# Masks added by VectorE, readout pieces inside the last attention steps, an earlier shared expert, and gathers that skip pad slots

**Profile.** How to read it: one execution, slowest core, us unless ns; L and a number is a source line. 1 busy time by engine, 2 the same in 40 slices (tenths; PEclk the granted TensorE clock), 3 DMA queues, 4 the chain that set the end, 5 groups by cost and what they waited for, 6 DMA issues and landing times.

```text
span 1887.4 us, 27342 instructions
## 1 busy us (share of the span) xinstructions
PE 1782.4 (94%) x9193; PEld 1218.7 (65%) x9193; DVE 961.8 (51%) x1875; ACT 532.2 (28%) x1346; POOL 545.3 (29%) x678
## 2 busy tenths in 40 slices
PE   5899999999989999989999998989989999999997
PEld 2767777777656666657444444437767777777775
DVE  7744334333357888982212124774444445555554
ACT  2201111110145566651112223003323223323322
POOL 0197000000144546550000000012433454444452
PEclk8999999999989999999999998999999999999999
DMA  9315000000163320013112122088888898889740
GB/s 370 105 56 160 26 25 26 23 28 1 43 229 109 109 73 19 28 61 143 33 46 90 45 89 73 1 289 247 263 240 237 235 259 226 254 248 262 177 120 1
DMA packets 93603, 239.28 MB, mean 127 GB/s; under 512 B 14304, under 2 KB 44000, under 8 KB 88736
## 3 DMA queue, kind: packets, MB, share of 16 engines
q0 software_dynamic: 31408, 98.86, 20.3%
q1 hardware_dynamic: 48352, 132.37, 19.7%
q10 hardware_dynamic: 13712, 6.31, 1.2%
HBM read 174.03 MB, written 79.71 MB: 134 GB/s over the span
## 4 chain that ended last, share of the span: by engine, by line
PE 74%; DMA 11%; DVE 7%; issue 3%; ACT 2%; SPq 1%; POOLq 1%; POOL 1%; ACTq 0%; DVEq 0%
PE banks L1708 12%; PE banks L2059 12%; PE banks L2207 11%; DMA out<-arena 9%; PE banks L1841 5%; PE banks L2215 5%; PE banks L1928 4%; PE banks L1941 3%; PE banks L1856 3%; DVE arena L1017 3%; PE banks L2181 3%; PE banks L2120 2%; PE banks L1902 1%; PE banks L2133 1%; PE banks L1895 1%
## 5 line engine op out<-in xcount | busy, mean ns | idle before, releaser
L2207 PE MATMUL banks<-arena 128*128 x1520 | 348.4, 383 | 0.0
L2207 PEld LDWEIGHTS banks<-arena 128*128 128x128 f32 x1520 | 285.1, 193 | 35.6 <-issue 0.3
L744 POOL DMA_INDIRECT out<-arena x95 | 152.2, 1602 | 323.2 <-DMA out<-arena 204.9
L1708 PE MATMUL banks<-arena 128*128 128x256 f32 x1056 | 233.9, 382 | 3.5 <-issue 1.9
L1017 DVE TENSOR_TENSOR arena<-arena 128x256 f32<-128x256 f32 (+9 forms) x344 | 229.3, 695 | 14.9 <-PE banks L2140 6.9
L2059 PE MATMUL banks<-arena 128*128 128x512 f32 x512 | 224.8, 594 | 0.0
L1708 PEld LDWEIGHTS banks<-arena 128*128 128x128 f32 x1056 | 201.0, 192 | 31.2 <-issue 2.3
L979 ACT ACTIVATE arena<-banks,mod,scale 128x128 f32<-128x128 f32 x380 | 142.8, 455 | 225.7 <-PE banks L2181 189.7
L2215 PE MATMUL banks<-arena 128*128 x380 | 178.7, 593 | 0.5 <-ACT arena L987 0.5
L1017 DVE TENSOR_TENSOR arena<-banks,arena 128x512 f32<-128x512 f32 (+2 forms) x101 | 56.4, 563 | 223.0 <-PE banks L2059 168.6
L2059 PEld LDWEIGHTS banks<-arena 128*128 128x128 f32 x512 | 95.4, 190 | 112.3 <-issue 109.9
(11 more groups left out here) (259 smaller groups left out, 2202.5 us busy)
## 6 DMA issues: line engine op xcount, KB each, us to landing
arena<-in_w_exp SPq DMA_DIRECT2D x32, 1536.0 KB, 9.6
arena<-in_w_mod SPq DMA_DIRECT2D x12, 2048.0 KB, 9.4
arena<-in_x SPq DMA_DIRECT2D x16, 1024.0 KB, 5.0
x_d<-arena SPq DMA_DIRECT2D x8, 1024.0 KB, 4.0
arena<-in_w_in SPq DMA_DIRECT2D x2, 3072.0 KB, 17.4
tab_d<-arena POOLq DMA_DIRECT2D x16, 288.0 KB, 2.8
arena<-tab_d POOLq DMA_DIRECT2D x16, 288.0 KB, 3.2
out<-arena SPq DMA_DIRECT2D x9, 512.0 KB, 17.6
```

The lines of the kernel that those rows point to most:

```text
L744: pool.indirect_dma_start(out, bass.IndirectOffsetOnAxis(ap=tok_idx[:, n:n + 1], axis=0), yo[:, n % HOLD], None, bounds_check=SEQ - 1, oob ...
L1708: mm = pe.matmul(bank, w_in[:, k, col:col + P], xnT[:, b % 2, k], start=(k == 0), stop=(k == KD - 1))
L2207: mm = pe.matmul(PS[4 + n % 2][:, 0:2 * EF], xT[:, n % 2, k], w, start=(k == 0), stop=(k == KD - 1))
```

**Starting point.**

- median of 3 runs: 1892.72 us (1887.59 to 1892.88)
- the profiled execution's own time: 1889.27 us
- its span: 1887.4 us
- busy: PE, DVE, ACT, POOL: 94%, 51%, 28%, 29%
- chain that ended last: PE, DMA, DVE: 74%, 11%, 7%
- granted clock of TensorE, mean: 0.976 of full speed
- DMA traffic of queue q0 (gathers and scatters): 98.86 MB

**Task.**

```python
# attention: 8 query heads, 2 key/value heads, blocks of 128, window of 128 to each side, 256 context keys
s_win = einsum(q, k_band) * scale                  # 128 x 384 for a block and head
s_win = where(abs(qpos - kpos) <= WINDOW and inside, s_win, -1e30)
p = softmax(concat([s_win, s_ctx, s_sink]))
o = p_win @ v_band + p_ctx @ v_ctx

# SSM readout, after the scan of both directions
y = d_skip * u + real(h @ c_mat)                   # then gelu and a gated linear unit

# experts: 32, the best 4 of each token, hidden width 128
scores = sigmoid(t @ router_w); idx = top_k(scores + bias, 4)
y = sum over the 4 of gate * ((silu(t @ w_gate) * (t @ w_up)) @ w_down)
y = y + (silu(t @ w_sh_gate) * (t @ w_sh_up)) @ w_sh_down
out = h_mid + g2 * y
```

**Change tried.**

- The mask matmuls go. For each of the two key/value heads of a pair VectorE runs one instruction that reads the scores, adds a mask of the same width (zeros where nothing is masked), writes the sum back to PSUM and leaves the row maximum; it took one maximum over both heads before.
- A quarter of the SSM readout is cut in four pieces that stand between the turns of the last attention step, and another quarter follows before the wait for the last scan unit. The rows of the modulation are taken in another order, which frees the banks in time.
- The position counts come before the second matmul group of the shared expert, the one-hot arrays have two buffers, and the first eight of the last 32 matmuls of the shared expert stand before its last input group. They use three banks (4, 5, 7) where it was four. The base of tiles 0 to 3 is stored by ScalarE's queue, that of the other 12 by SyncE's; experts 0 and 1 are loaded ahead of it and experts 2 and 3 behind it. Five gathers may start before the last shared matmul.
- The cleared block is gone: gathers have a bounds check and skip the slots that hold no token.

```diff
 def scores(g, ab):                       # TensorE
-    for side in (near, far):
...
-        mm = pe.matmul(o, identb[:, :], m, start=False, stop=True)
     mm.then_inc(s_ps, 1)
 def maximum(g, ab):                      # VectorE
-    src = lines[:, at:at + 2 * step].rearrange("p (k n) -> p k n", n=step)[:, :, 0:n]
-    link(dve.tensor_reduce(mx[:, g % 2, h], src, AX.X, ALU.max))
+    for kv in range(NKV):
+        at = head_at(g, ab, kv)
+        src = lines[:, at:at + n]
+        ins = dve.tensor_tensor_reduce(out=src, in0=src, in1=maskb[:, mask_at(g, kv):mask_at(g, kv) + n], scale=1.0,
+                                       scalar=-3.0e38, op0=ALU.add, op1=ALU.max,
+                                       accum_out=mx[:, g % 2, 2 * ab + kv:2 * ab + kv + 1])
+    link(ins)
 # TensorE, the attention steps (READ = (0, 2, 1, 3))
     turn_p(q, 0)
+    readout_in_drain(s, 0)               # readout(0, 0) in step NGRP + 1 alone
...
     turn_p(q, 3)
+    readout_in_drain(s, 2)
...
+for sl_ in range(4):
+    readout(READ[1], sl_)
 pe.wait_ge(unit_done, NU)
...
+for m in READ[2:]:
+    for sl_ in range(4):
+        readout(m, sl_)
 # TensorE, the shared expert and the tables
 shared_in(0, 0)
-shared_in(0, 1)
...
 mm.then_inc(pos_ps, 1)
+shared_in(0, 1)
...
 tokens(3)
+shared_down(0)
 shared_in(3, 1)
+for i in range(1, TB):
+    shared_down(i)
 pe.wait_ge(sh_act, TB)
-for i in range(TB):
-    shared_down(i)
 # VectorE
-    if k >= 1:
-        dve.wait_ge(tok_ps, k)
+    if k >= 2:
+        dve.wait_ge(tok_ps, k - 1)
...
-expert_tables()
-for d in range(2 * NTILE):
+for d in range(8):
+    add_shared(d)
+experts_of_tiles()
+for d in range(8, 16):
+    add_shared(d)
+expert_tables()
+for d in range(16, 2 * NTILE):
     add_shared(d)
 # SyncE
-for e in range(RING):
-    load_expert(e)
+load_expert(0)
+load_expert(1)
 for n, t in enumerate(BASE_BY_SP):
     sp.wait_ge(ysh_out, 2 * (t + 1))
...
+load_expert(2)
+load_expert(3)
 # GpSimd
 def gather(n):
-    if n == 3:
+    if n == 5:
         pool.wait_ge(shy_ps, 2 * NTILE)
...
     pool.indirect_dma_start(xg[:, n % ROWS_IN], None, x2_d,
-                            bass.IndirectOffsetOnAxis(ap=tok_idx[:, n:n + 1], axis=0)).then_inc(xg_in[n % ROWS_IN], 16)
+                            bass.IndirectOffsetOnAxis(ap=tok_idx[:, n:n + 1], axis=0),
+                            bounds_check=SEQ - 1, oob_is_err=False).then_inc(xg_in[n % ROWS_IN], 16)
```

More of the change, by code:

```diff
@@ L74 @@
 RING = 4
-ROWS = SEQ + P
 XW = D + NR
 HOLD = 7
-BASE_BY_ACT = range(0, NTILE - 3, 2)
-BASE_BY_SP = [t for t in range(NTILE) if t not in BASE_BY_ACT]
+BASE_EARLY = range(4)
+BASE_BY_SP = range(4, NTILE)
+DOWN_BANKS = (4, 5, 7)
 ROWS_IN = 6
@@ L217, in block_kernel @@
         oh_p = cut(16384, NTILE * P // 2).bitcast(BF16)
+        oh_p2 = cut(17408, NTILE * P // 2).bitcast(BF16)
         oh_t = cut(18432, NTILE * 2 * NT // 2).bitcast(BF16)
+        oh_t2 = cut(42496, NTILE * 2 * NT // 2).bitcast(BF16)
+        hot_p, hot_t = (oh_p, oh_p2), (oh_t, oh_t2)
         sl2 = cut(19968, 2, TW)
@@ L232, in block_kernel @@
         gate = cut(17152, 4)
-        zero = cut(51520, 64)
         ident = sb("ident", [P, P])
-        identb = sb("identb", [P, P], BF16)
-        maskb = sb("maskb", [P, 2 * P], BF16)
+        maskb = sb("maskb", [P, 10 * P], BF16)
         pack = sb("pack", [P, N_PACK])
@@ L272, in block_kernel @@
         U_d = nc.dram_tensor("U_d", [P, NG, NCHUNK], F32).ap()
-        x2_d = nc.dram_tensor("x2_d", [ROWS, XW], F32).ap()
+        x2_d = nc.dram_tensor("x2_d", [SEQ, XW], F32).ap()
         pack_in = sem("pack_in")
@@ L347, in block_kernel @@
         gates_done, rows_ready = sem("gates_done"), sem("rows_ready")
-        zero_done, tables_done = sem("zero_done"), sem("tables_done")
+        tables_done = sem("tables_done")
         scattered = [sem(f"scattered{i}") for i in range(2)]
@@ L367, in block_kernel @@
         TAB_STORES = 16 * 2 * (NU // 2)
-        MOD2 = (4, 5, 10, 11, 6, 7, 8, 9)
+        MOD2 = (6, 7, 8, 9, 4, 5, 10, 11)
+        GATE_ROWS = {4: (0, 0), 5: (0, 1), 10: (1, 0), 11: (1, 1)}
+        READ = (0, 2, 1, 3)
         NGRP = 2 * NTILE
@@ L390, in head_at, with mask_at @@
             return 1536 * ab + (0 if kv == 0 else 896 if full else 1024)
+        def mask_at(g, kv):
+            i = g // 2
+            if len(window(i)) == 3:
+                return P if kv == 0 else 0
+            return 2 * P if i == 0 else 6 * P
         def pt_before(g):
@@ L550, in _ @@
                     .then_inc(base_stored, 16)
-                if n < RING - 1:
-                    announce(n)
+                if n in (5, 9):
+                    announce((5, 9).index(n))
+            load_expert(2)
+            load_expert(3)
+            announce(2)
             sp.wait_ge(tables_done, 1)
@@ L574, in _ @@
             pool.wait_ge(ident_in, 32)
-            pool.tensor_copy(identb[:, :], ident[:, :])
-            pool.tensor_copy(maskb[:, :], mask_st).then_inc(consts_b, 1)
+            pool.memset(maskb[:, :], 0.0).then_inc(consts_b, 1)
             pool.wait_ge(consts_b, 1)
+            pool.tensor_copy(maskb[:, P:2 * P], mask_st[:, 0:P])
+            pool.tensor_copy(maskb[:, 3 * P:4 * P], mask_st[:, P:2 * P])
+            pool.tensor_copy(maskb[:, 6 * P:7 * P], mask_st[:, 0:P]).then_inc(consts_b, 1)
+            pool.wait_ge(consts_b, 2)
             pool.wait_ge(mats_done, 2)
@@ L693, in _ @@
                     conv_piece(s // 2)
-            pool.wait_ge(z_ps, 8)
-            pool.memset(zero, 0.0).then_inc(zero_done, 1)
             pool.wait_ge(cst_in, 48)
@@ L746, in scatter @@
                     .then_inc(scattered[n % 2], 16)
-            pool.wait_ge(rows_ready, 48)
+            pool.wait_ge(rows_ready, 16)
             pool.wait_ge(idx_done, 1)
@@ L907, in _ @@
                     exponential(s, 1, 1)
-            for r in range(8):
-                act.wait_ge(y_ps, r + 1)
+            for n in range(8):
+                r = 2 * READ[n // 2] + n % 2
+                act.wait_ge(y_ps, n + 1)
                 dst = Yc[:, r // 4].rearrange("p t (a s q h) -> p a q s t h", a=2, q=2, h=GH)
@@ L918, in _ @@
                 act.activation(th[:, w % 2], PS[w], ACT.Tanh, scale=0.5, bias=hbglu[:, w % 2:w % 2 + 1]).then_inc(z_out, 1)
[L920 to L925, removed]
             def statistics(pp):
@@ L934, in statistics @@
                 act.activation(ss[:, pp % 2], ss[:, pp % 2], ACT.Sqrt, scale=1.0 / D, bias=eps[:, :]).then_inc(std2_done, 1)
-            clear_pad_rows()
             statistics(0)
@@ L957, in _, with store_base @@
             act.activation(lgt, lgt, ACT.Sigmoid).then_inc(sig_done, 1)
+            def store_base(t):
+                act.wait_ge(ysh_out, 2 * (t + 1))
+                act.dma_start(out[t * P:(t + 1) * P, :].rearrange("p (k c) -> p k c", c=P), wide(t))\
+                    .then_inc(base_stored, 16)
             act.wait_ge(o2_ps, 4 * NPP)
@@ L962, in _ @@
             for tb in range(TB):
+                if tb == TB - 1:
+                    for t in BASE_EARLY:
+                        store_base(t)
                 act.wait_ge(shg_ps, tb + 1)
@@ L968, in _ @@
                 act.activation(hsh[:, tb], PS[2 + tb % 2], ACT.Copy).then_inc(sh_act, 1)
[L969 to L972, removed]
             def turned(n):
@@ L1375, in maximum @@
             def maximum(g, ab):
-                n, at, h = n_keys(g), head_at(g, ab, 0), slice(2 * ab, 2 * ab + 2)
-                step = head_at(g, ab, 1) - at
+                n, h = n_keys(g), slice(2 * ab, 2 * ab + 2)
                 dve.wait_ge(s_ps, 2 * g + ab + 1)
-                src = lines[:, at:at + 2 * step].rearrange("p (k n) -> p k n", n=step)[:, :, 0:n]
                 if g >= 2:
                     dve.wait_ge(es_done, g - 1)
-                link(dve.tensor_reduce(mx[:, g % 2, h], src, AX.X, ALU.max))
+                for kv in range(NKV):
[5 more added lines that the diff above has]
+                link(ins)
                 j = 2 * (g % 2) + ab
@@ L1411, in modulation_taken @@
                 dve.wait_ge(mcol_ps, 2 + i)
-                if i < 4:
+                if MOD2[i] in GATE_ROWS:
                     dve.wait_ge(mats_in, 32)
-                    dst = (g1bc if i < 2 else g2bc)[:, (i % 2) * 512:(i % 2 + 1) * 512]
+                    which, half = GATE_ROWS[MOD2[i]]
+                    dst = (g1bc, g2bc)[which][:, half * 512:(half + 1) * 512]
                     tt(dst, PS[1], dst, ALU.add).then_inc(m2_out, 1)
@@ L1417, in modulation_taken @@
                     src = PS[1][:, 0:P].rearrange("p (c j) -> p c j", j=32)[:, :, 0]
-                    tt(mod2[:, 4 * (i - 4):4 * (i - 3)], src, pk("b_mod", 4 * MOD2[i], 4), ALU.add).then_inc(m2_out, 1)
+                    tt(mod2[:, 4 * (MOD2[i] - 6):4 * (MOD2[i] - 5)], src, pk("b_mod", 4 * MOD2[i], 4), ALU.add).then_inc(m2_out, 1)
             for s in range(NGRP + LAG + 1):
@@ L1547, in _, with experts_of_tiles @@
```

(83 more changed lines are left out.)

**Predicted.** TensorE was taken to bound all three places where the change acts, by different margins. The terms 8 + 5 + 5 + 14 = 32 us off 1893 us gave 1861 us, 8 times in 10 between 1843 and 1888 us.

**Effect.** New time over old: 0.9831, so faster.

The changed kernel takes 1858.57 us (median of 4 runs, 1854.5 to 1861.1) where the kernel before takes 1890.15 us (4 runs); the ratio is 0.9831, 95% interval 0.9804 to 0.9858.

What follows compares the result with a forecast made beforehand.

Steps and rivals of the forecast that it cites:

- Masks: Attention: removing mask matmuls, 21 us over 64 pairs, nets 8 us, as VectorE near 97% of a step returns part as waits.
- 13 us that were to come back as waits: Attention: VectorE gains 7 to 25 us of work, so part of the 21 us returns as waits for the maximum.
- the gross gain: Attention: a pair's two mask matmuls take about 0.33 us in the chain of waits, so 64 pairs give 21 us.
- the 1.6 to 1.9 estimated: Attention: VectorE's two masking instructions over 640 elements take 1.6 to 1.9 us a pair, against 1.49 for one maximum.
- Drain: Attention's drain: readout fills the last wait for the scan, 3.3 us, and some copy waits of about 0.7 us; 5 us.
- Tables and shared expert: 1146 to 1200 us, TensorE idle 11.7 us: earlier position counts start VectorE's chain earlier, matmul work stays; 5 us.
- Experts: Expert tiles, 1265 to 1512 us: fewer gathered rows, earlier base and moved expert loads recover 14 of 21 us lost.
- The strongest case against: Attention: masking at half the maximum's rate, about 3 us a pair, makes VectorE the bound, total about 1920 us; slower 0.10.

**Why the time fell by what was forecast, and why two of the reasons were wrong.**

The kernel went from 1890.15 to 1858.57 us, 31.6 us less; 32 had been forecast, as 8 in attention, 5 in its drain, 5 in tables and shared expert, and 14 in the experts. That the sum came out within half a microsecond is in part luck: a term of 7 us was missing, the one for the experts was too large, and the clock had no term at all.

- **The main cause is not one part: waits of TensorE went at four places, with them time at its lower clock at three, and the mask matmuls went from the body of attention.** The stages of the two traces give 6.8 us at the head of attention, 7.8 in its body, 5.4 in the drain, 4.1 in the shared expert and 10.9 in the experts. In the body matmuls are gone; at the other places waits are. Three parts were also tried alone on the kernel before: the order of the modulation rows took 7.0 us off, the gathers that skip pad slots 5.3, the masks by VectorE 2.6. That is 14.9 us together. The other half of the gain, in the drain, the shared expert and the order of stores and loads, is read from the traces and was not tried part by part.
- **The clock, which the prediction left out.** From the first scores of attention to the end TensorE was busy for 25.4 us less and idle for 9.6 us less than before, and the mask matmuls are worth only 9 or 10 us of its busy time. TensorE stood idle for 4.91 us at the head of attention, 3.3 us in the drain and 6.2 us at the first expert tiles; behind these waits its granted clock was at or near the lower level while it was busy without a gap (0.50 from 855 to 860 us, 0.56 from 1273 to 1278 us). In the changed kernel it was 1.00 at the same places. The mean was 0.9765 of full speed in 31 executions of the kernel before, and 0.980 to 0.986 in the four of the changed one. What the spans fall short of full speed is by this 44 us and 33 us, so some 11 us of the gain may be clock. That is an estimate and an upper bound, as a part of it falls on time in which TensorE is idle; no run sets the clock apart.
- **The head of attention: a term that was missing.** The new order puts modulation rows first that need no `b_mod`, and VectorE's wait of 4.93 us for that broadcast goes, with TensorE's idle time and lower clock behind it (mean 0.89 from 530 to 560 us before, 1.00 after). As the only change it took the kernel before from 1887.26 to 1880.21 us. The change had been made to free the banks in time, and the prediction counted nothing for it.
- **Masks: the size was near, the reason wrong.** 8 us net of 21 had been forecast, because VectorE, near 97% busy, would give the rest back as waits. The body of attention shrank by 7.8 us, with the masks alone by 8.5. But with no masks anywhere it still shrank by only 9.7, so VectorE's part costs about 1 us; and beside mask matmuls that were kept, VectorE's masking, 10 us of added work, made the body only 1.0 us longer. Of the 13 us that were to come back as waits, TensorE's idle time in the body of the changed kernel shows 3.5 (7.1 to 10.6 us). The step that failed is the gross gain: 0.33 us a pair was read off the chain of work that ended last, but the four matmuls behind the masks that turn the probabilities take 0.59 us on it instead of 0.43 once the masks are gone. The masking took 1.67 us a pair, within the 1.6 to 1.9 estimated, and VectorE was busy for 95% of the window from 700 to 800 us. That it comes as two instructions agrees with the Trainium skill, "VectorE: DVE Perf Modes", section "Two Vector instructions with no wait between them", by which an operation that also writes out its accumulator is the main one and an accumulator read; the trace shows 0.85 and 0.14 us, of which some 0.1 us overlap. As a total, the masks alone were worth 2.6 us with an interval up to none at all, since the `b_mod` wait grew to 7.31 us in that kernel.
- **The hidden start of the turns.** The chain shows 0.43 us for four such turns when mask matmuls stand before them and 0.59 us when other matmuls do. The Trainium skill, "TensorE: Matmul & The Clock Gate", Part 2, "What happens when you issue a matmul", says that the drain of one matmul overlaps the fill of the next, so that an isolated one costs more than one in a stream. No run here shows that this is the 0.16 us. Whether they are such a fill or the wait for the turns' own weights was not told apart.
- **Drain: right in size.** 5 us had been forecast for filling the scan's 3.3 us wait and the short waits for copies; 5.4 us were measured from the last scores to the end of the readout. Only some 2 us of it are idle time that went; some 3 us are the same 432 matmuls at a mean granted clock of 1.00 instead of 0.94. The early pieces meet a new wait of 2.3 us for the readout matrix's load. It was read from the traces alone.
- **Tables and shared expert: right in size.** 5 us had been forecast and 4.1 measured. The idle time of 11.7 us from 1146 to 1200 us, named as the room for it, largely stays: 10.7 us from 1126 to 1180 us, the same 54 us of the changed kernel. The gain lies between the first and the last shared matmul (99.7 to 95.6 us), where TensorE waited 2.8 us for VectorE's one-hot arrays and 0.7 us for ScalarE before, and waits 1.5 us for VectorE in their place now. It too was read from the traces alone.
- **Experts: too large, and for the wrong reason in part.** 14 us had been forecast, from gathers that move a third fewer rows, a base stored earlier, and loads out of its way; 10.9 were measured, known to some 4 us: 6.8 us less idle time of TensorE, and 4.1 us less busy time for the same tiles. The skipped rows took 5.3 us off the kernel before when they were the only change. With them read again the changed kernel took 1858.44 us against 1858.57, so in the new schedule they bring less, nothing to some 4 us; that both cover the same loss is likely and not shown. What the schedule removes is ScalarE's 25 us of issuing stores ahead of its first tile, for which TensorE waited 6.2 us and now 1.85, the lower clock behind that wait, and some 7 us of delay of the first scatter. How much the order of the weight loads gives was not tried alone.
- **The strongest case against did not come up.** It had the masking instruction at half the rate of the maximum, 3 us a pair and 1920 us in all. It took 1.67 us, and VectorE had the room.

**What to carry to other kernels.**

Look for the wait that a reordering removes by the way: the first user of a late load in an in-order queue stops all behind it, here for 4.93 us, and it stands in the trace as one bracket. A matmul group's share of the chain is an upper bound for what its removal gives, as the next group may have been starting under it; here half came back. Records of one engine can overlap, so take the cost of a pair from its start to its end: 1.67 us, not the 1.98 that the records add up to. Count the clock when a wait goes: behind waits of 3.3 to 6.2 us TensorE ran at its lower level for a while, and the time it lost there stands as busy time. Two remedies for the same bottleneck (fewer bytes, earlier stores) need not add: 5.3 us alone was 0 to some 4 us beside the other.

**What the runs showed that had not been expected.**

- VectorE took up 10 us of added work in 275 us of attention for 1.0 us, though it had been 90% busy: its idle time lay where the work fell.
- The issue of a 512 KB store held ScalarE's queue for 2.86 to 11.45 us, five times in a row, while SyncE's queue issued its own stores and loads, and for 0.54 to 0.65 us when four were issued before that traffic.
- Gathers with a third of their rows out of bounds sent as many packets as before, 31408 on their queue with the scatters, and GpSimd's gather instruction went from 0.98 to 1.04 us. Only the bytes fell, from 98.86 to 82.11 MB.
